# Hybrid state-space, attention and expert layer on one core: who makes the low parts of six weight slots, and where two high parts stand

## The chip, the cores and the metric

The kernel runs on one core of one Trainium2 chip. The metric is the device time of one execution in microseconds (us); several executions are timed and the median is given. Engines are named as in the profile: PE is the matrix engine, PEld its weight load, DVE VectorE, ACT ScalarE, POOL GpSimd, SP SyncE. An engine name with a q ("SPq") is that engine's queue of DMA issues.

## The reference, cut to what matters

The layer takes 512 tokens of width 1024. After a norm, one wide projection feeds a state-space group (`z`, `xbc`, `dt`) and an attention group (`q`, `k`, `v`, `f`); both results go through an output projection and a residual, then a routed mixture of 32 experts.

```
h = rmsnorm(x, norm_mix_w[l])
proj = h @ w_in[l]
z = proj[..., OFF_Z:OFF_XBC]
xbc = jax.nn.silu(causal_dwconv(proj[..., OFF_XBC:OFF_DT], conv_w[l], conv_b[l]))
...
y_ssm = rmsnorm(y_ssm * jax.nn.silu(z), ssm_norm_w[l])
...
y_att = rmsnorm(forgetting_attention(q, k, v, log_f), att_out_norm_w[l])
x = x + jnp.concatenate([y_ssm, y_att], axis=-1) @ w_out[l]
x = x + hierarchical_moe(rmsnorm(x, norm_ffn_w[l]), ...)
```

Everything is float32. The change concerns how the first columns of `w_in` and the tokens `x` are brought to PE.

## The kernel before, in words

**Passes and slots.** The two projections are done in 15 column blocks of 512 (`BLOCKS`), each in four passes, each pass in eight tiles (`pass_tile(n, k)`, k over the eight 128-row pieces of the contraction). Passes are numbered 0 to 59: 0 to 7 are the two blocks of `z`, 8 to 19 `xbc`, 20 to 35 `q` and `k`, 36 to 43 `v`, 44 to 59 the output projection. A block's eight pieces of weight, 128 x 512, are its *slots*, so slot i belongs to block i // 8: slots 0 to 7 are read by passes 0 to 3, slots 8 to 15 by passes 4 to 7.

**High and low parts.** A float32 product is made of three matrix products (`three`, lines 1110 to 1112): high by high, high by low, low by high. Each slot therefore goes through three steps: SP loads it into one of six buffers (`raw`, `load_weight_slot`, line 338); ACT copies it, rounded, into one of ten (`wh`, `high(i)`, line 786); DVE or POOL subtracts the copy from the original (`wl`, `weight_low`, line 261). I call these the slot's load, its *high* and its *low*. `low_engine` says which engine makes a low: odd slots DVE and even slots POOL, except for slots 50 to 97, which are all DVE's. The tokens go through the same steps in chunks c of 128 tokens, first unscaled for `z`: PE turns the chunk (`chunk_transpose`, line 1081), DVE multiplies by the norm weight (`chunk_mix`, line 1588), ACT makes the high (`chunk_high`, line 796), DVE the low (`chunk_low`, line 1600), each in two halves.

**What waits for what.** Each engine has one queue, worked off in the written order. The first tile of a slot waits on PE for the low (`low_made`). The load of slot i waits on SP for the low of slot i - 6, since it takes its buffer; the high of slot i, from 10 on, waits on ACT until slot i - 10 was read by the last pass of its block (`slot_read`). Within blocks, highs and lows are made behind the passes: `slots_after(n)` gives seven slots after the third pass of a block and one after the fourth, so slots 10 to 16 stand behind pass 2 and slot 17 behind pass 3. From pass 44 on they are made behind single tiles instead:

```
def slot_after(n, k):

    b, j = divmod(n, 4)
    i = b * KC + k + HL
    return [i] if j == 3 and i < NSLOT else []
```

where KC is 8, HL is 10 and NSLOT 120. The attention is dealt out in 32 steps over the tiles of passes 44 to 51 (`attention_steps`); N_SO is 44, N_AO 52.

**The order at the start.** ACT's order is written by hand: highs 0 and 1, chunk 0, highs 2 to 5, chunk 1, highs 6 and 7, then squares of the tokens (`x_square`) and chunks 2 and 3, `rstd`, highs 8 and 9, and the passes' results. On DVE: `chunk_mix(0)`, low 1, `chunk_low(0)`, lows 3 and 5, `chunk_mix(1)`, low 7, `chunk_low(1)`, then chunks 2 and 3, low 9, eight multiplications of the tokens by the norm (`normalise`, line 1607), the lows behind passes 2 and 3 (`lows_after`), and eight lows of the normalised tokens (`hTl`, line 1631). POOL makes lows 0 to 8 of the even slots (`lows(0, HL)`), a row of constants, two DMAs of a cleared table (lines 611 and 612), and then further lows (`lows(HL, LOW_BY_DVE)`). PE turns chunks 0 and 1, works pass 0, turns chunk 2, and turns chunk 3 in the middle of pass 1; in the middle of pass 2 it spreads the norm over the partitions (`rstd_rows`, line 1090), and between passes 4 and 5 it sums for `dt` and `f` (`step_sums`, line 1099).

Of the kernel before, what the change touches and what calls it, by code (L numbers as in the profile page):

```python
# [52 lines left out]
HL = 10  # L53
LOW_BY_DVE, LOW_BY_BOTH = 5 * 8 + HL, 11 * 8 + HL
# [5 lines left out]
N_Z, N_XBC, N_QK, N_V, N_SO, N_AO, N_END = 0, 8, 20, 36, 44, 52, 60  # L60
# [12 lines left out]
def attention_steps(n, k):  # L73

    first, end = ((max(0, i) * NSTEP + 53) // 54 for i in ((n - N_SO) * KC + k, (n - N_SO) * KC + k + 1))
    return range(min(first, NSTEP), min(end, NSTEP))
# [6 lines left out]
def hybrid_layer(nc, x, norm_mix_w, w_in, conv_w, conv_b, dt_bias, a_log, d_skip, ssm_norm_w, q_norm_w, k_norm_w,  # L83
# [7 lines left out]
    with ExitStack() as ctx:  # L91
# [17 lines left out]
        def sem(name):  # L109
            if name not in sems:  # L110
                sems[name] = ctx.enter_context(nc.semaphore(name))
            return sems[name]
# [126 lines left out]
        def slot_read(eng, i):  # L239

            b, k = divmod(i, KC)
            if k < KC - 1:
                eng.wait_ge(sem("slot_used"), b * (KC - 1) + k + 1)
            else:
                eng.wait_ge(sem("pass_done"), 4 * b + 4)

        def low_engine(what, i):

            if what == "w" and LOW_BY_DVE <= i < LOW_BY_BOTH:
                return "dve"  # L250
            return "dve" if i % 2 else "pool"

        def low_made(eng, what, i):

            by = low_engine(what, i)
            eng.wait_ge(sem(f"{what}_low_{by}"), sum(low_engine(what, k) == by for k in range(i + 1)))

        def low_part(eng, what, i, low, full, high):

            eng.wait_ge(sem(what + "_high"), i + 1)  # L260
            eng.tensor_tensor(low, full, high.bitcast(F32), ALU.subtract).then_inc(sem(f"{what}_low_{low_engine(what, i)}"), 1)  # L261

        def weight_low(eng, i):
            low_part(eng, "w", i, wl[:, i % HL, :], raw[:, i % RAW, :], wh[:, i % HL, :])

        def chunk_cols(c, half):
            return slice(half * KC // 2, (half + 1) * KC // 2), slice(c * P, (c + 1) * P)
# [15 lines left out]
# [5 lines that stand above are left out]
# [483 lines left out]
        def _(act):  # L771
# [9 lines left out]
            def high(i):  # L781

                act.wait_ge(sem(f"raw_in{i % RAW}"), 16 * (i // RAW + 1))
                if i >= HL:
                    slot_read(act, i - HL)
                act.activation(wh[:, i % HL, :], raw[:, i % RAW, :], ACT.Copy).then_inc(sem("w_high"), 1)  # L786

            def highs_after(n):
                for i in slots_after(n):
                    high(i)  # L790

            def chunk_high(c):
                for half in range(2):
                    k, t = chunk_cols(c, half)
                    act.wait_ge(sem("x_mixed"), 2 * c + half + 1)
                    act.activation(xTh[:, k, t], hTf[:, k, t], ACT.Copy).then_inc(sem("xT_high"), 1)

            def x_square(c):
                act.wait_ge(sem(f"x_in{c}"), 16)
                act.activation(zs[:, c, :], xin[:, c, :], ACT.Square, accum_out=ssq[:, c:c + 1]).then_inc(sem("x_squared"), 1)  # L800
# [5 lines left out]
            chunk_high(0)  # L806
            for i in range(2, 6):
                high(i)
            chunk_high(1)
            high(6)  # L810
            high(7)
            x_square(0)
            chunk_high(2)
            x_square(1)
# [9 lines left out]
            for n in range(N_Z, N_XBC):  # L824
                i = n - N_Z
# [79 lines left out]
            def y_square(c):  # L905
                act.wait_ge(sem("gated"), c + 1)
                act.activation(Pe[:, 0:2, :].rearrange("p a t -> p (a t)"), zs[:, c, :], ACT.Square, accum_out=yss[:, c:c + 1]).then_inc(sem("y_squared"), 1)
                act.wait_ge(sem("y_squared"), c + 1)
# [3 lines left out]
            for i in range(16):  # L912
                n = N_QK + i
# [14 lines left out]
            def y_high(k):  # L928
                act.wait_ge(sem("yT_scaled"), k + 1)
                if k == 0:  # L930
                    act.wait_ge(sem("gated"), TC)
                act.activation(m["syTh"][:, k, :], yTf[:, k % 2, :], ACT.Copy).then_inc(sem("yT_high"), 1)
# [17 lines left out]
            def heads_out(hp):  # L950

                act.wait_ge(sem("pv_done"), TC * hp + TC)
                act.activation(ayTh[:, hp, :], ps[7][:], ACT.Copy, scale=cvec[:, CV_ATT + hp:CV_ATT + hp + 1]).then_inc(sem("ay_high"), 1)
                if hp:
                    act.wait_ge(sem("ay_summed"), hp)
                else:
                    low_made(act, "yT", KC - 2)
                    low_made(act, "yT", KC - 1)
                act.activation(ysq[:], ps[7][:], ACT.Square).then_inc(sem("ay_squared"), 1)

            for i in range(8):
                n = N_V + i
                act.wait_ge(sem("pass_done"), n + 1)
                if i == 0:
                    act.wait_ge(sem("diag_done"), 4 * TC)
                    act.wait_ge(sem("y_skip"), TC)
                act.activation(V[:, i % 4, (i // 4) * BLK:(i // 4 + 1) * BLK], ps[n % 2][:], ACT.Copy).then_inc(sem("v_copied"), 1)
                for k in SSD_OUT.get(i, ()):
                    y_high(k)
                highs_after(n)  # L970
                if 2 <= i < 6:
                    y_square(i - 2)
                if i == 5:
                    rstd(yss[:], yln[:], rs_s[:], "y", DS)
                    act.wait_ge(sem("slots_cleared"), 32)
                    p_exp(0)
                    p_exp(1)

            for n in range(N_SO, N_AO):
                for k in range(KC):  # L980
                    for i in slot_after(n, k):
                        high(i)
                    for s in attention_steps(n, k):
                        if s + 1 < NSTEP:
                            p_exp(2 * s + 2)
                        pt_store(2 * s)
                        if s + 1 < NSTEP:
                            p_exp(2 * s + 3)
                        if s and s % TC == 0:
                            heads_out(s // TC - 1)  # L990
                    if n == N_AO - 1 and k == 0:
                        heads_out(NHP - 1)
            load_gate_up(act, 0, 0)
# [573 lines left out]
        def _(dve):  # L1567
# [291 lines left out]
            def heads_low(hp):  # L1859

                dve.wait_ge(sem("ay_high"), hp + 1)
                dve.wait_ge(sem("ay_squared"), hp + 1)
                dve.scalar_tensor_tensor(out=ayTl[:, hp, :], in0=ps[7][:], scalar=cvec[:, CV_ATT + hp:CV_ATT + hp + 1],
                                         in1=ayTh[:, hp, :].bitcast(F32), op0=ALU.mult, op1=ALU.subtract).then_inc(sem("ay_low"), 1)

            for n in range(N_V, N_SO):
                if n == N_V + 6:
                    p_scale(0)
                for k in SSD_OUT.get(n - N_V, ()):
                    yT_scale(k)  # L1870
                    if k % 2 == 0 and k:
                        output_low(dve, k - 1)
                if n == N_V + 5:
                    row_max(0)
                    row_max(1)
                if n == N_V + 6:
                    output_low(dve, KC - 1)
                lows_after(n)

            for n in range(N_SO, N_AO):  # L1880
                for k in range(KC):
                    for i in slot_after(n, k):
                        if low_engine("w", i) == "dve":
                            weight_low(dve, i)
                    for s in attention_steps(n, k):
                        if s + 1 < NSTEP:
                            row_max(2 * s + 2)
                            row_max(2 * s + 3)
                        pt_store(2 * s + 1)
                        if s + 1 < NSTEP:  # L1890
                            p_scale(s + 1)
                        if s and s % TC == 0:
                            heads_low(s // TC - 1)
                    if n == N_AO - 1 and k == 0:
                        heads_low(NHP - 1)
                if n == N_SO:
                    dve.wait_ge(sem("residual_in"), 16)
                    dve.wait_ge(sem("y_rstd"), 1)
                add_residual(n - N_SO)
# [197 lines left out]
```

## Time and profile before

| | us |
|---|---|
| median of 3 timed executions | 774.96 |
| lowest and highest of them | 772.83, 776.06 |
| the profiled execution, timed | 770.93 |
| its span in the trace | 769.3 |

The profile is one execution. "Busy" is the time in which an engine had an instruction in work; the idle time in front of an instruction is given with the work that ended it. Times in the trace are counted from the span's start, and about 1.6 us of the timed execution lie outside the span. Matrix products overlap, so the distance from one's start to the next one's start, not its own duration, is what it costs PE.

### The profile page before, as it was taken

To read this page: it belongs to the slowest core of one execution; us is meant where nothing else is said; L and a number is where in the kernel's file an instruction comes from. 1 tells how busy PE (TensorE), PEld (TensorE's weight loads), DVE (VectorE), ACT (ScalarE), POOL (GpSimd) and SP (SyncE) were. 2 spreads that over 40 slices of the span, in tenths; PEclk is the share of its full clock that TensorE was granted. 3 is DMA by queue.
4 is the path that set the end of the run, shared out by engine and by line. 5 is a ranking of instruction groups with operands and counts; after the bars stand their busy time and mean duration, and the time that the engine had idled before them with its cause. 6 is when DMAs were issued, how large, how long until landed. Compare 5 with 4: busy or idle time off the path is not lost.

```text
span 769.3 us, 10687 instructions
## 1 busy us (share of the span) xinstructions
PE 705.6 (92%) x3988; PEld 481.0 (63%) x3988; DVE 380.4 (49%) x758; ACT 279.4 (36%) x648; POOL 145.4 (19%) x126
## 2 busy tenths in 40 slices
PE   6999999999999999999999999978999778786973
PEld 5867888788788888666666688866434223232541
DVE  5876777775868724766776653481112111111210
ACT  4934643554454535544564432321212111121200
POOL 3413330430302102100120032011121211111110
PEclk9999999999999999999999999987999989898998
DMA  8333213330303123500110059797999999999991
GB/s 280 84 110 110 81 43 97 110 95 15 96 15 110 29 94 97 185 35 1 45 66 2 1 194 415 312 386 288 406 411 396 393 408 413 407 411 408 400 327 38
DMA packets 44038, 150.33 MB, mean 195 GB/s; under 512 B 11556, under 2 KB 11648, under 8 KB 32208
## 3 DMA queue, kind: packets, MB, share of 16 engines
q1 hardware_dynamic: 38384, 134.61, 45.7%
q0 software_dynamic: 4720, 8.70, 4.5%
q10 hardware_dynamic: 880, 6.30, 2.1%
q8 instruction: 34, 0.56, 0.3%
q14 instruction: 20, 0.16, 0.1%
HBM read 145.09 MB, written 12.88 MB: 205 GB/s over the span
## 4 chain that ended last, share of the span: by engine, by line
PE 65%; SPq 18%; DVE 6%; DMA 6%; ACT 3%; issue 2%; POOL 0%; POOLq 0%; ACTq 0%; DVEq 0%
PE bank L1110 13%; PE bank L1112 12%; PE bank L1111 12%; SPq L367 8%; SPq L395 5%; SPq L381 5%; DMA s_gu<-in_w_expert_up_dram 4%; PE bank L1513 4%; PE bank L1347 3%; PE bank L1319 2%; PE bank L1542 2%; PE bank L1489 2%; PE bank L1333 2%; DVE s_wl L261 2%; PE bank L1227 2%
## 5 line engine op out<-in xcount | busy, mean ns | idle before, releaser
L1513 PE MATMUL bank<-s_gu,s_xgT 128*64 128x512 f32 x352 | 86.5, 648 | 26.1 <-DMA s_gu<-in_w_expert_up_dram 26.1
L261 DVE TENSOR_TENSOR s_wl<-s_raw,s_wh 128x512 fp32r<-128x512 f32 x84 | 88.4, 1090 | 26.1 <-ACT s_wh L786 25.6
L786 ACT ACTIVATE s_wh<-s_raw 128x512 fp32r<-128x512 f32 x120 | 74.0, 630 | 40.9 <-PE bank L1112 18.4
L1513 PEld LDWEIGHTS bank<-s_gu,s_xgT 128*64 128x64 f32 x352 | 28.7, 149 | 83.0 <-issue 83.0
L1110 PE MATMUL bank<-s_wh,s_hTh 128*128 128x512 f32 x192 | 78.8, 410 | 0.0
L261 POOL TENSOR_TENSOR s_wl<-s_raw,s_wh 128x512 fp32r<-128x512 f32 x36 | 53.5, 1499 | 131.9 <-ACT s_wh L786 131.3
L1112 PE MATMUL bank<-s_wh,s_hTl 128*128 128x512 f32 x192 | 75.1, 391 | 0.0
L1111 PE MATMUL bank<-s_wl,s_hTh 128*128 128x512 f32 x192 | 74.8, 389 | 0.0
L2046 DVE COPY s_hidT<-bank 128x256 f32<-128x256 f32 x16 | 6.8, 424 | 116.2 <-PE bank L1522 116.2
L1542 PE MATMUL bank<-s_dn,s_hidT 128*64 128x512 f32 x256 | 58.5, 598 | 1.0 <-DVE s_hidT L2046 1.0
L940 ACT ACTIVATE s_Pe<-bank,s_nmax 128x128 f32<-128x128 f32 (+3 forms) x64 | 33.7, 526 | 53.6 <-DVE s_nmax L1840 53.6
L1041 ACT ACTIVATE s_sg<-bank,s_slot_scale 128x256 f32<-128x256 f32 x16 | 7.6, 474 | 124.7 <-PE bank L1513 104.1
L1111 PEld LDWEIGHTS bank<-s_wl,s_hTh 128*128 128x128 f32 x192 | 36.1, 188 | 8.3 <-issue 1.4
L1110 PEld LDWEIGHTS bank<-s_wh,s_hTh 128*128 128x128 f32 x192 | 36.1, 188 | 8.2 <-issue 1.4
L1112 PEld LDWEIGHTS bank<-s_wh,s_hTl 128*128 128x128 f32 x192 | 36.0, 188 | 7.8
L712 POOL DMA_INDIRECT out_dram<-s_yrow,s_slot_rows x16 | 25.2, 1576 | 82.5 <-DVE s_yrow L2052 57.3
L701 POOL DMA_INDIRECT s_xg<-x_rows,s_slot_rows x16 | 16.6, 1037 | 124.0 <-PE bank L1473 120.5
L1110 PE MATMUL bank<-s_hTh,s_wh 128*128 128x512 f32 x96 | 38.4, 400 | 0.0
L1112 PE MATMUL bank<-s_hTh,s_wl 128*128 128x512 f32 x96 | 37.5, 391 | 0.0
L1111 PE MATMUL bank<-s_hTl,s_wh 128*128 128x512 f32 x96 | 37.4, 390 | 0.0
L1542 PEld LDWEIGHTS bank<-s_dn,s_hidT 128*64 128x64 f32 x256 | 16.9, 136 | 30.5 <-issue 27.1
L2052 DVE TENSOR_SCALAR s_yrow<-bank,s_slot_scale 128x512 f32<-128x512 f32 x16 | 12.0, 751 | 48.2 <-PE bank L1542 48.2
(282 smaller groups left out, 1370.4 us busy)
## 6 DMA issues: line engine op xcount, KB each, us to landing
s_gu<-in_w_expert_gate_dram SPq DMA_DIRECT2D x30, 1024.0 KB, 24.5
s_dn<-in_w_expert_down_dram SPq DMA_DIRECT2D x28, 1024.0 KB, 24.1
s_gu<-in_w_expert_up_dram SPq DMA_DIRECT2D x28, 1024.0 KB, 25.3
s_raw<-in_w_in_dram SPq DMA_DIRECT2D x88, 256.0 KB, 3.4
s_raw<-in_w_out_dram SPq DMA_DIRECT2D x32, 256.0 KB, 3.7
s_xin<-in_x_dram SPq DMA_DIRECT2D x4, 512.0 KB, 5.9
s_zs<-in_x_dram SPq DMA_DIRECT2D x1, 2048.0 KB, 10.0
s_gu<-in_w_expert_gate_dram ACTq DMA_DIRECT2D x2, 1024.0 KB, 10.6
```

The source lines that it names most:

```text
L261: eng.tensor_tensor(low, full, high.bitcast(F32), ALU.subtract).then_inc(sem(f"{what}_low_{low_engine(what, i)}"), 1)
L367: sp.dma_start(m[f"gu{b}"][:, half, which, :, :].rearrange("p k f -> p (k f)"), src).then_inc(sem(f"gu_in{b}"), 16)
L381: sp.dma_start(m[f"gu{p % NGU}"][:, half, which, rows, :], src).then_inc(sem(f"late_up_in{p}_{part}" if which else f"gu_in{p % NGU}"), 16)
L395: sp.dma_start(m[f"dn{b}"][:, half, :, :].rearrange("p k n -> p (k n)"), src).then_inc(sem(f"dn_in{b}"), 16)
L712: pool.indirect_dma_start(out=out[:, :], out_offset=bass.IndirectOffsetOnAxis(ap=slot_rows[:, p:p + 1], axis=0), in_=m["yrow"][:, j, :], i ...
L786: act.activation(wh[:, i % HL, :], raw[:, i % RAW, :], ACT.Copy).then_inc(sem("w_high"), 1)
L940: act.activation(Pe[:, v % 3, 0:n], ps[4 + v % 3][:, 0:n], ACT.Exp, bias=nmax[:, v:v + 1], accum_out=rsum[:, v:v + 1]).then_inc(sem("p_exp ...
L1110: pe.matmul(dst, ah, bh, start=start, stop=False)
L1111: pe.matmul(dst, ah, bl, start=False, stop=False)
L1112: return pe.matmul(dst, al, bh, start=False, stop=stop)
L1513: last = pe.matmul(ps[j][r, :].rearrange("p (w f) -> p w f", w=2), m["xgT"][:, j, k, r], gu[:, half, :, k, :], start=(k == 0), stop=(k == ...
L1542: last = pe.matmul(ps[6 + nb][r, :], m["hidT"][:, j, at:at + CAP], dn[:, half, q, nb * BLK:(nb + 1) * BLK], start=(q == 0), stop=(q == 1))
```

## The change

Three edits. `low_engine` gives slots 10 to 15 all to DVE. On ACT, highs 6 and 7 are moved in front of the second chunk's highs. In the loops of ACT and DVE over passes 44 to 51, the parts of a slot are made behind the attention's step instead of in front of it, in the first tile of pass 44.

```
         def low_engine(what, i):
 
-            if what == "w" and LOW_BY_DVE <= i < LOW_BY_BOTH:
+            if what == "w" and (HL <= i < HL + 6 or LOW_BY_DVE <= i < LOW_BY_BOTH):
                 return "dve"
             return "dve" if i % 2 else "pool"
...
             for i in range(2, 6):
                 high(i)
-            chunk_high(1)
             high(6)
             high(7)
+            chunk_high(1)
             x_square(0)
...
+            def tile_highs(n, k):
+                for i in slot_after(n, k):
+                    high(i)
+
...
             for n in range(N_SO, N_AO):
                 for k in range(KC):
-                    for i in slot_after(n, k):
-                        high(i)
+                    highs_last = n == N_SO and k == 0
+                    if not highs_last:
+                        tile_highs(n, k)
                     for s in attention_steps(n, k):
...
+                    if highs_last:
+                        tile_highs(n, k)
...
+            def tile_lows(n, k):
+                for i in slot_after(n, k):
+                    if low_engine("w", i) == "dve":
+                        weight_low(dve, i)
+
...
                 for k in range(KC):
-                    for i in slot_after(n, k):
-                        if low_engine("w", i) == "dve":
-                            weight_low(dve, i)
+                    lows_last = n == N_SO and k == 0
+                    if not lows_last:
+                        tile_lows(n, k)
                     for s in attention_steps(n, k):
...
+                    if lows_last:
+                        tile_lows(n, k)
```

On ACT the first place is the head of the program. `s_wh` are highs of weight slots, `s_xTh` the highs of a chunk of tokens, `s_zs,s_ssq` the squares.

```order
 L786 ACTIVATE s_wh<-s_raw 128x512 x2
 L796 ACTIVATE s_xTh<-s_hTf 128x4x128 x2
-L786 ACTIVATE s_wh<-s_raw 128x512 x4
+L786 ACTIVATE s_wh<-s_raw 128x512 x6
 L796 ACTIVATE s_xTh<-s_hTf 128x4x128 x2
-L786 ACTIVATE s_wh<-s_raw 128x512 x2
 L800 ACTIVATE s_zs,s_ssq<-s_xin 128x1024
```

The two highs of slots 6 and 7 now follow that of slot 5 directly, and the second chunk's two halves stand behind them; nothing else on ACT has another place.

On DVE the place is the one behind the norm of the tokens. First the kernel before: `s_hTf` are the tokens multiplied by the norm, `s_wl` the lows of weight slots, `s_hTl` the lows of the tokens.

```order
L1622 TENSOR_SCALAR s_sq<-s_ident,s_rx 128x128 x4
L261 TENSOR_TENSOR s_wl<-s_raw,s_wh 128x512
L1607 TENSOR_TENSOR s_hTf<-s_hTf,bank 128x512 x8
L261 TENSOR_TENSOR s_wl<-s_raw,s_wh 128x512 x4
L1631 TENSOR_TENSOR s_hTl<-s_hTf,s_hTh 128x512 x8
```

The same place of the changed kernel, whose lines stand seven lower:

```order
L1629 TENSOR_SCALAR s_sq<-s_ident,s_rx 128x128 x4
L261 TENSOR_TENSOR s_wl<-s_raw,s_wh 128x512
L1614 TENSOR_TENSOR s_hTf<-s_hTf,bank 128x512 x8
L261 TENSOR_TENSOR s_wl<-s_raw,s_wh 128x512 x7
L1638 TENSOR_TENSOR s_hTl<-s_hTf,s_hTh 128x512 x8
```

Four lows (slots 11, 13, 15 and 17) have become seven (10 to 15 and 17), in front of the tokens' lows. On POOL the row of lows behind the table's two DMAs is three shorter, so that it begins with slot 16; the rows behind it are the same. PE's and SP's orders are the same.

## Rows read from the trace of the kernel before

**Rows 1.** The page: the span, and busy time of each engine (share of the span, instructions).

```profile
span 769.3 us, 10687 instructions
PE 705.6 (92%) x3988; PEld 481.0 (63%) x3988; DVE 380.4 (49%) x758; ACT 279.4 (36%) x648; POOL 145.4 (19%) x126
```

**Rows 2.** PE's waits over the whole span: us in total, times, longest.

```profile
PE bank L1513 <- DMA s_gu<-in_w_expert_up_dram: 26.1, 6, 5.8
...
PE bank L1110 <- DVE s_wl L261: 1.7, 1, 1.7
...
PE bank L1110 <- POOL s_wl L261: 1.0, 1, 1.0
```

**Rows 3.** Timeline of PE: start, duration, what, count, [idle before and what ended it].

```profile
15.65 0.40 PE L1112 MATMUL bank<-s_wh,s_xTl 128*128 128x512 f32 x1
17.00 0.49 PE L1110 MATMUL bank<-s_wh,s_xTh 128*128 128x512 f32 x1 [0.95 <-POOL s_wl L261]
...
18.49 1.04 PE L1081 MATMUL bank<-s_ident,s_xin 128*128 128x128 f32 x8
...
39.32 0.39 PE L1112 MATMUL bank<-s_wh,s_xTl 128*128 128x512 f32 x1
41.41 0.50 PE L1110 MATMUL bank<-s_wh,s_xTh 128*128 128x512 f32 x1 [1.70 <-DVE s_wl L261]
```

**Rows 4.** Timeline of ACT, same columns.

```profile
8.98 2.62 ACT L786 ACTIVATE s_wh<-s_raw 128x512 fp32r<-128x512 f32 x4 [0.28 <-DMA s_raw<-in_w_in_dram]
13.85 1.23 ACT L796 ACTIVATE s_xTh<-s_hTf 128x512 fp32r<-128x512 f32 x2 [2.25 <-DVE s_hTf L1588]
14.98 1.14 ACT L786 ACTIVATE s_wh<-s_raw 128x512 fp32r<-128x512 f32 x2
...
35.54 3.22 ACT L786 ACTIVATE s_wh<-s_raw 128x512 fp32r<-128x512 f32 x6
```

**Rows 5.** Timeline of DVE, same columns.

```profile
11.63 1.58 DVE L261 TENSOR_TENSOR s_wl<-s_raw,s_wh 128x512 fp32r<-128x512 f32 x1
...
13.13 1.27 DVE L1588 TENSOR_TENSOR s_hTf<-bank,s_cvec 128x512 f32<-128x512 f32 x2
...
17.42 2.15 DVE L1600 SCALAR_TENSOR_TENSOR s_xTl<-bank,s_cvec,s_xTh 128x128 fp32r<-128x128 f32 x8
...
36.72 4.63 DVE L261 TENSOR_TENSOR s_wl<-s_raw,s_wh 128x512 fp32r<-128x512 f32 x1 [2.31 <-ACT s_wh L786]
...
45.63 4.90 DVE L1631 TENSOR_TENSOR s_hTl<-s_hTf,s_hTh 128x512 fp32r<-128x512 f32 x8
```

**Rows 6.** The page's costliest groups: all lows of weight slots on DVE.

```profile
L261 DVE TENSOR_TENSOR s_wl<-s_raw,s_wh 128x512 fp32r<-128x512 f32 x84 | 88.4, 1090 | 26.1 <-ACT s_wh L786 25.6
```

**Rows 7.** Timeline of POOL.

```profile
11.00 1.66 POOL L261 TENSOR_TENSOR s_wl<-s_raw,s_wh 128x512 fp32r<-128x512 f32 x1
...
36.42 0.60 POOL L612 DMA_DIRECT2D slots<-s_slot_init  x1
37.03 3.76 POOL L261 TENSOR_TENSOR s_wl<-s_raw,s_wh 128x512 fp32r<-128x512 f32 x3
```

**Rows 8.** Loads of slots 6 and 7: issue duration (ns), first and last start; landing.

```profile
L338 SPq DMA_DIRECT2D s_raw<-in_w_in_dram x2: 327/328/328, 7.3 to 8.4; - x2
...
DMA to landing us min/median/max: 3.8/4.0/4.3
```

**Rows 9.** Loads of token chunks 2 and 3, the same columns.

```profile
L412 SPq DMA_DIRECT2D s_xin<-in_x_dram x2: 432/432/433, 8.8 to 9.3; - x2
...
DMA to landing us min/median/max: 5.8/6.2/6.6
```

**Rows 10.** Chain of work that ended last, up to 46 us: start, duration, what.

```profile
4.23 6.71 DMA s_raw<-in_w_in_dram
...
17.49 0.23 PE bank L1111
```

**Rows 11.** Timeline of SP: its first load of expert weights.

```profile
456.20 1.01 SPq L395 DMA_DIRECT2D s_dn<-in_w_expert_down_dram  x2
```

## The prediction

> **What bounds the kernel now.** I read the page first: PE is busy for 92% of the span of 769.3 us [rows 1]. Then the list of PE's waits: 26.1 us go to expert weights in the last third, and among the passes just two waits are for the low of a weight slot, one for POOL (1.0 us) and one for DVE (1.7 us) [rows 2]. The timeline of PE puts them at 17.00, the first tile of slot 6, and at 41.41, the first tile of slot 11 [rows 3]. In an unbroken row the chain gives one product 0.23 us [rows 10], so a tile of three takes 0.69. Measured from start to start, the first wait costs 17.00 - (15.65 + 0.23) = 1.12 us and the second 41.41 - (39.32 + 0.23) = 1.86 us.
>
> Both lie on the chain that ended last. Behind them each pass, its highs and its lows follow PE's own progress, and the first load of expert weights stands on SP behind pass 51, at 456.20 [rows 11], so the DMA stream of the last third starts when PE lets it. What PE saves in the first 45 us should reach the end.
>
> Why the two lows are late: high 6 stands on ACT behind the second chunk's highs, and there ACT sat idle for 2.25 us until the chunk's product with the norm weight came [rows 4]. That product came from DVE right behind low 5, which ran from 11.63 for 1.58 us [rows 5], its load having landed at 4.23 + 6.71 = 10.94 [rows 10]. In the middle, low 11 on DVE began at 36.72 and took 4.63 us, to 41.35 [rows 5], while POOL made lows 10, 12 and 14 without a gap, 37.03 to 40.79, 1.25 each [rows 7]. A subtraction of the same shape on DVE, the tokens' lows, takes 4.90 / 8 = 0.61 us with POOL idle [rows 5]. So some 4.0 of the 4.63 us were DVE standing still until POOL was through.
>
> **The change, part by part.**
>
> *The third edit* does nothing. Pass 44 is the first of its block (44 = 4 x 11), so `slot_after(44, 0)` is empty; there is no high or low to put behind the step, and the orders of ACT and DVE don't differ there. 0 us.
>
> *Highs 6 and 7.* Four highs, 2 to 5, end at 8.98 + 2.62 = 11.60 [rows 4]. The loads of slots 6 and 7 are issued at 7.3 and 8.4 and land after 3.8 to 4.3 us, so by 12.7 at the latest [rows 8]. Two highs cost 1.14 us in a row or 0.63 alone: high 7 ends between 12.8 and 13.3. The second chunk's first half is ready at 13.13 + 0.64 = 13.8 [rows 5]; the two highs fit into ACT's idle 2.25 us and delay nothing. If that cover were gone, each microsecond by which slot 7 lands after 13.2 would push the chunk's highs by as much.
>
> POOL's low 4 ends at 11.00 + 1.66 = 12.66 [rows 7]; low 6 can follow at once and ends at 13.9, where PE wants it at 15.88. What is late next is DVE. Low 5 waits there from 11.63 and came through 0.55 us after low 4 ended. If POOL goes on without a gap, as at 37.03, low 5 ends at 13.9 + 0.6 = 14.5 instead of 13.2. PE wants slot 5 at 15.88 - 0.69 = 15.19, so that costs nothing by itself. Behind it on DVE stand the chunk's product (1.27 us, to 15.8), low 7 (0.6, to 16.4; PE wants it at 16.57) and the chunk's lows (2.15, to 18.5). These ended at 17.42 + 2.15 = 19.57 before, and the third chunk's product follows them directly. Its tokens have landed by 9.3 + 6.6 = 15.9 [rows 9], and PE, which turned them at 18.49 [rows 3], turns them 1.1 earlier. So DVE's row of chunks, on which the norm and everything on ACT up to high 10 hang, moves forward by 1.0 us in this worse case, and by PE's 1.12 where low 5 gets through. I take **1.0 us**, since the rows at 36.72 and 37.03 are the nearest to a POOL without gaps.
>
> The Trainium skill ("SBUF — State Buffer", section "SBUF: two separate sides") says that a DVE instruction with two SBUF inputs and a GpSimd instruction take turns on a shared port pair, and that whichever starts first keeps it for its whole length. By that, low 11, which began 0.31 us ahead of POOL's low 10, would have been through by 37.4; the rows show it 0.56 us behind POOL's third low, so the measurement decides here. By the page low 5 would not be delayed, and the sum would be 0.1 us larger.
>
> *Lows 10 to 15.* High 10 ends at 35.54 + 0.63 = 36.17, five more follow at 0.52 each [rows 4]; moved by 1.0 they end at 35.2 to 37.8. DVE is idle there (2.31 us ahead of low 11). POOL has its second table DMA until 36.42 + 0.60 = 37.02 [rows 7], now 36.0, and then a single low, 16, which must await a load that itself awaits low 10. What DVE pays for a low with a DMA issue of POOL's beside it no row shows alone; I bound it by holding low 10 until 36.0. For the rest the lower end is 0.61, the mean of all 84 lows 1.09 [rows 6], and the dearest with one POOL low beside it 1.58. Nearest is 0.61, since POOL has nothing there to read. Then lows 10 to 15 end at 36.6 to 39.7. PE wants slot 11 at 39.55 - 1.0 = 38.55, slot 10 0.69 earlier, and slot 15 four tiles later, at 41.3; lows come at least 1.2 us ahead. The second wait goes wholly: **1.86 us**.
>
> Behind the six stand low 17 and the tokens' lows on DVE. The loads of slots 16 and 17 wait on SP for lows 10 and 11, which come at 36.6 and 37.2 instead of 38.3 and 41.35, so these too come earlier; the tokens' lows are wanted by pass 8, three passes on. Three lows fewer on POOL gain nothing of their own: its next row waits for pass 6.
>
> *Sum:* 1.0 + 1.86 = 2.9 us. The span goes from 769.3 to 766.4, the profiled execution from 770.93 to 768.1. The median of the timed runs, 774.96, lies 4.0 above that execution; off it the same 2.9 give **772.1 us**, 0.37% less. Half a per cent, 3.9 us, is about what a measurement of this kernel can tell from no change: its three runs lie 3.2 us apart.
>
> **The rivals.**
>
> *Six lows in a row at the contended price.* If DVE pays for each what low 5 paid, 1.58, low 15 ends at 36.0 + 9.5 = 45.5, 4.2 us after PE wants it; 1.0 + 1.86 - 4.2 makes the kernel 1.3 us slower, 776.3. The place is slot 15's first tile, and the change turns to a loss from 1.36 us a low ((41.3 + 2.86 - 36.0) / 6). For it speaks low 11's 4.63; against it, that this needs POOL subtracting all the while, and it has one low left there. At the mean, 1.09, low 15 is 1.2 late and the gain 1.7: 773.3.
>
> *One of the two waits stays.* Slot 7 may land late, or the chunk's lows come just in time, so that PE waits for tokens in place of slot 6; then 1.9 us remain, 773.1. Against it speak the 0.5 to 1.0 us of room for slot 7 and the chunk's lows due at 18.5, of which pass 1 needs the first half, at 17.5, when it starts at about 18.1.
>
> *It doesn't arrive.* The last third waits 26.1 us for expert weights [rows 2]; if the DMA's pace there were set by something other than its start, the time would stay at 775.0. Against it speaks that the stream begins behind pass 51.
>
> **How the numbers follow.** The forecast gets 0.72, a wait that stays (or the mean price) 0.14, no arrival 0.08, the contended price 0.06. The time is that of the likeliest, 772.1. The range takes in the rivals up to 775.0 and the runs' own scatter, about 1 us of a median of three, and below the forecast twice this scatter: 769.6 to 775.5. The forecast stands 1.0 us short of half a per cent; scatter carries it over the line about one time in four, so faster gets 0.20. Slower by over 3.9 us needs a price of 2 us a low or more, 0.04. The rest, 0.76, is within half a per cent.
>
> **What would show it.** Right: PE's list of waits has no line for a low of a weight slot; POOL's low 6 stands directly behind low 4, and low 5 on DVE ends near 14.5 (or near 13.2, as the page has it); lows 10 to 15 take some 0.61 us each and end by 39.7; SP's first expert load is issued near 453.3 instead of 456.20. Wrong: a wait of PE on the chunk's lows in pass 1, a wait at slots 12 to 15, or a first expert load 2.9 us earlier with an unchanged end.

## The result, and the profile after

The changed kernel takes 768.04 us (median of five runs, 767.77 to 769.45) against 774.93 for the kernel before (772.51 to 776.06): ratio 0.9929, 95% interval 0.9907 to 0.9952. It is faster by 0.7%, where 772.1 us was forecast, with 769.6 as the low end of the range. The prediction was wrong. The profiled execution of the changed kernel takes 768.04 us too, and that is 2.9 us less than the 770.93 of the one before, just what the sum had said. Both numbers have to be explained.

First the page of the changed kernel, its span and PE's busy time, which answer to [rows 1].

```profile
span 766.3 us, 10687 instructions
...
PE 705.7 (92%) x3988; PEld 481.8 (63%) x3988; DVE 376.4 (49%) x761; ACT 279.4 (36%) x648; POOL 141.9 (19%) x123
```

PE's waits, the list of the whole span (us in total, times, longest), against [rows 2]:

```profile
PE bank L1520 <- DMA s_gu<-in_w_expert_up_dram: 25.9, 6, 5.8
PE bank L1088 <- DMA s_xin<-in_x_dram: 3.3, 2, 1.7
...
PE bank L1326 <- ACT s_Pe L940: 1.5, 1, 1.5
```

No line is left for a low of a weight slot. The wait for expert weights is as long as before, so its start moved and not its length. The third line is a wait in pass 44, which matters below.

The timeline of the changed kernel (start, duration, what, count, idle before and what ended it), by engine: PE, ACT, POOL, DVE and SP. PE's lines stand seven lower than before.

```profile
15.89 1.03 PE L1088 MATMUL bank<-s_ident,s_xin 128*128 128x128 f32 x8
...
40.46 3.65 PE L1106 MATMUL bank<-s_hTf,s_wdtf 128*32 128x256 f32 x32
...
8.60 3.31 ACT L786 ACTIVATE s_wh<-s_raw 128x512 fp32r<-128x512 f32 x5 [0.27 <-DMA s_raw<-in_w_in_dram]
12.27 0.63 ACT L786 ACTIVATE s_wh<-s_raw 128x512 fp32r<-128x512 f32 x1 [0.36 <-DMA s_raw<-in_w_in_dram]
13.47 1.23 ACT L796 ACTIVATE s_xTh<-s_hTf 128x512 fp32r<-128x512 f32 x2 [0.56 <-DVE s_hTf L1595]
...
9.31 4.68 POOL L261 TENSOR_TENSOR s_wl<-s_raw,s_wh 128x512 fp32r<-128x512 f32 x3 [2.43 <-ACT s_wh L786]
...
33.63 0.61 POOL L612 DMA_DIRECT2D slots<-s_slot_init  x1
...
11.30 1.54 DVE L261 TENSOR_TENSOR s_wl<-s_raw,s_wh 128x512 fp32r<-128x512 f32 x1 [0.17 <-ACT s_wh L786]
12.76 1.28 DVE L1595 TENSOR_TENSOR s_hTf<-bank,s_cvec 128x512 f32<-128x512 f32 x2
...
33.62 3.70 DVE L261 TENSOR_TENSOR s_wl<-s_raw,s_wh 128x512 fp32r<-128x512 f32 x6 [1.79 <-ACT s_wh L786]
...
39.59 4.89 DVE L1638 TENSOR_TENSOR s_hTl<-s_hTf,s_hTh 128x512 fp32r<-128x512 f32 x8
...
453.42 1.01 SPq L395 DMA_DIRECT2D s_dn<-in_w_expert_down_dram  x2
```

Read it in three steps. **The front**: highs 6 and 7 end at 12.90, in the gap that ACT had before the chunk's highs; POOL makes lows 2, 4 and 6 in a row, and PE turns the third chunk of tokens at 15.89 instead of 18.49 [rows 3], 2.60 us earlier. **The middle**: DVE makes lows 10 to 15 in one row, 3.70 / 6 = 0.62 us each, and is done at 37.32. PE begins the step sums (the 32 small products behind the early passes) at 40.46; in the trace of before they begin at 45.05, so PE is 4.59 us earlier there. **The end**: the first load of expert weights is issued at 453.42 instead of 456.20 [rows 11], just 2.78 us earlier. Between 45 and 453 us, 4.59 - 2.78 = 1.81 us were given back. The stretch that gave them back is in pass 44. Busy time by engine (with counts), granted clock (1.00 is 2.4 GHz, 0.50 is 1.2 GHz), DMA share and GB/s, first of the changed kernel:

```profile
core 0: us, PE busy (x) PEld busy (x) DVE busy (x) ACT busy (x) POOL busy (x), PEclk, DMA share, GB/s
...
318.30:321.80 3.50, 3.50 (x12) 2.16 (x14) 1.74 (x5) 1.53 (x5) 0.00 (x0) 0.51 1.02 392
```

The kernel before, over the part that holds its wait and the work behind it:

```profile
316.00:328.00 12.00, 10.85 (x63) 6.08 (x63) 8.67 (x20) 5.66 (x18) 0.00 (x0) 1.00 0.90 324
```

The changed kernel's PE ran at 1.2 GHz for nearly all of its 3.5 us, behind the wait of 1.5 us for ACT (`s_Pe`, line 940); the stretch begins 2.0 us after that wait ended (316.35). The profiled execution of before had the same kind of wait, 1.2 us long and ended at 320.65, and stayed at 2.4 GHz. All twenty profiles of this case sort by this stretch: from the step sums to the first expert load the eleven without it (`before`, `c_before` and others) need 410.3 to 411.9 us, the nine with it 413.0 to 414.2. So the two profiles agree with the forecast by luck: 4.6 us of early gain met 1.8 us of lower clock in the changed kernel's execution, which is none the less a usual one for it (768.04 us, its median), while the one of before, at 770.93, is among the fastest that kernel has.

### The profile page after: what moved, and what is told of

Same layout as the page of the kernel before. It is cut to its first block, busy times and chain, and to the rows that moved or that the text cites. A ratio compares the mean times of both kernels' runs of the same rounds, so it can differ in the third digit from the quotient of the medians.

```text
span 766.3 us, 10687 instructions
## 1 busy us (share of the span) xinstructions
PE 705.7 (92%) x3988; PEld 481.8 (63%) x3988; DVE 376.4 (49%) x761; ACT 279.4 (36%) x648; POOL 141.9 (19%) x123
## 4 chain that ended last, share of the span: by engine, by line
PE 66%; SPq 18%; DMA 6%; DVE 5%; ACT 2%; issue 2%; POOL 0%; POOLq 0%; ACTq 0%; DVEq 0%
PE bank L1117 14%; PE bank L1119 13%; PE bank L1118 13%; SPq L367 8%; SPq L395 5%; SPq L381 5%; PE bank L1520 4%; DMA s_gu<-in_w_expert_up_dram 4%; PE bank L1354 3%; PE bank L1326 2%; PE bank L1549 2%; PE bank L1496 2%; PE bank L1340 2%; PE bank L1234 2%; PE bank L1330 1%
## 5 line engine op out<-in xcount | busy, mean ns | idle before, releaser
L1520 PE MATMUL bank<-s_gu,s_xgT 128*64 128x512 f32 x352 | 86.8, 650 | 25.9 <-DMA s_gu<-in_w_expert_up_dram 25.9
L261 DVE TENSOR_TENSOR s_wl<-s_raw,s_wh 128x512 fp32r<-128x512 f32 x87 | 84.6, 1012 | 24.4 <-ACT s_wh L786 24.1
L261 POOL TENSOR_TENSOR s_wl<-s_raw,s_wh 128x512 fp32r<-128x512 f32 x33 | 50.1, 1532 | 130.6 <-ACT s_wh L786 130.1
```

Source lines behind the costliest of these rows:

```text
L1520: last = pe.matmul(ps[j][r, :].rearrange("p (w f) -> p w f", w=2), m["xgT"][:, j, k, r], gu[:, half, :, k, :], start=(k == 0), stop=(k == ...
```

## The experiments

Each run is timed against the kernel before on the same chip; "mean" is over the timed executions. In the five sets the kernel before has 133 executions, 770.36 to 776.35 us, with means from 772.95 to 773.24 (773.07 over all). The changed kernel, in the 18 executions of the result, `k_both` and `c_after`, has a mean of 768.28. The gain in the mean is thus 4.8 us. The expectations set two theories against each other; they are named where the numbers decide.

**Which edit does it.** `k_highs` has only the second edit, `k_lows` only the first, `k_both` these two without the third, and `c_before` is the kernel before unchanged.

```
# k_lows, and k_both
-            if what == "w" and LOW_BY_DVE <= i < LOW_BY_BOTH:
+            if what == "w" and (HL <= i < HL + 6 or LOW_BY_DVE <= i < LOW_BY_BOTH):
# k_highs, and k_both
-            chunk_high(1)
             high(6)
             high(7)
+            chunk_high(1)
```

> The kernel before, run as its own control. Theory A (the change takes two waits of 1.1 and 1.9 us out and no more, and the timed runs of before scatter): its median lies within 0.3% of the kernel before's in this call, and its profile again shows 769 to 770 us. Theory B (the waits also cost clock in most executions, and the one profiled before was a lucky one): some executions list a span of 771 to 774 us with a lower granted clock than 0.970, and the profile may show half-clock stretches of PE that the first one had not.

> Only highs 6 and 7 moved in front of the second chunk's highs. Theory A: 1.0 to 1.1 us less than before (ratio 0.9986), the wait at slot 6 gone, the wait at slot 11 still 1.7 us. Theory B (each wait costs its length and then some clock): 2 to 4 us less, ratio 0.995 to 0.997.

> Only lows 10 to 15 given to DVE. Theory A: 1.9 us less than before (ratio 0.9976), the wait at slot 11 gone, the one at slot 6 still 1.0 us. Theory B: 3 to 4 us less, ratio 0.995 to 0.996.

> Both, without the third edit. The third edit is empty by the orders, so this is the changed kernel again: ratio to before as measured for it, 0.9907 to 0.9952, under either theory. Theory A would have it closer to 0.996 when repeated; theory B at 0.992 to 0.994.

Measured: `c_before` 773.2 us, 0.9995 (0.9979 to 1.001); `k_highs` 771.56, 0.9971 (0.9953 to 0.9988); `k_lows` 772.31, 0.998 (0.9963 to 0.9997); `k_both` 767.59, 0.9923 (0.9902 to 0.9945). The third edit adds nothing. The executions of `c_before` span 769.1 to 773.4 us at granted clocks of 0.964 to 0.968, as theory B allowed, so the first profile of the kernel before was a lucky one. In the mean the second edit alone gives 1.9 us, the first alone 1.3, both together 5.2: more than their sum. `k_lows` fits theory A and not B (0.996 lies outside its interval), `k_both` B and not A (0.996 lies outside here too), and `k_highs` rules out neither. Each edit moves its own place: in `k_highs` the third chunk is turned at 16.89, and the way from there to the step sums stays 26.4 us long; in `k_lows` it is turned at 18.54. The profile of `k_lows` shows why its share was small there. Its timeline of PE and the busy time by stretch:

```profile
16.87 0.50 PE L1110 MATMUL bank<-s_wh,s_xTh 128*128 128x512 f32 x1 [2.01 <-POOL s_wl L261]
```

```profile
18.10:21.50 3.40, 3.40 (x13) 2.91 (x12) 3.03 (x10) 0.92 (x2) 0.00 (x0) 0.50 0.35 51
```

PE came to slot 6 earlier than in [rows 3] and stood idle for 2.01 us instead of 0.95; low 6 came at about the same time, 16.87 against 17.00. Soon behind this wait, from 18.10, PE ran at 1.2 GHz for 3.4 us, and the way from slot 6 to the fourth chunk took 1.64 us longer (16.87 to 23.62, against 17.00 to 22.11). The wait at slot 6 has no length of its own: it ends when the low is there, and swallows whatever PE gained in front of it. `k_highs` still has the other wait, in its list of PE's waits:

```profile
PE bank L1110 <- DVE s_wl L261: 1.6, 1, 1.6
```

**Do the two waits cost clock?** `f_both` is the kernel before, with products that nobody reads put in front of the two late tiles, so that PE is busy while it would wait. `w_idle` is the changed kernel with a new wait of some 4 us at slot 11 (for lows of the tokens that are wanted much later), and `w_fill` is the same wait with 17 unread products in front.

```
# f_both, on the kernel before
+                def busy(bank, at, count):
+                    for r in range(count):
+                        pe.matmul(ps[bank][:], xTh[:, 0, 0:P], wh[:, at, :], start=True, stop=True)
+                if n == 0 and k == 6:
+                    busy(4, 0, 5)
+                if n == 4 and k == 3:
+                    busy(3, 9, 8)
# w_idle, on the changed kernel (w_fill: busy(3, 9, 17) in front of the wait)
+                if n == 4 and k == 3:
+                    pe.wait_ge(sem("hT_low"), 2)
```

> The changed kernel again. Both theories: 5 to 6 us less than before in the median, granted clock mostly 0.967 or more, and pass 0 ending on PE between 15.5 and 17 us, depending on when PE's products go from 0.43 to 0.23 us apart.

> The kernel before with matrix products that nothing uses: 5 in front of the tile of slot 6 and 8 in front of that of slot 11, so that PE works while it waits. The lows come no earlier, so the two waits' own cost stays. Theory A2 (the change gains its two waits, which are longer in most executions than in the one profiled, and nothing by the clock): no gain over before, ratio 0.999 to 1.001. Theory B2 (idle PE in the first 45 us also costs clock behind it): 1 to 2 us less than before, ratio 0.9975 to 0.9985, a narrower spread, and the granted clock of its executions nearer to the changed kernel's.

> The changed kernel with a wait of some 4 us put on PE in front of slot 11's tile (for the second of the tokens' lows). Theory A2: 4 us more than the changed kernel. Theory B2: 5.5 to 6 us more, and a half-clock stretch of PE right behind the wait in the profile.

> The same wait, with 17 matrix products that nothing uses in front of it, so that PE is busy for all but a little of it. Theory A2: the same time as with the idle wait. Theory B2: 1.5 to 2 us less than with the idle wait, 4 us more than the changed kernel, no half-clock stretch behind it.

Measured: `c_after` (the changed kernel again) 767.71 us, 0.994 (0.9918 to 0.9963); `f_both` 772.62, 1.0007 (0.9992 to 1.0021); `w_idle` 775.47, 1.0032 (1.0014 to 1.0051); `w_fill` 772.7, 0.9991 (0.9978 to 1.0005). The granted clocks of `c_after`, expected mostly at 0.967 or more, are 0.962 to 0.968. With both waits of the kernel before filled nothing is gained, as theory A2 has it: that they cost clock behind them in most executions is not borne out. A longer wait does. `w_idle`, its wait and the busy time behind it:

```profile
PE bank L1117 <- DVE s_hTl L1640: 3.6, 1, 3.6
```

```profile
40.60:47.40 6.80, 5.37 (x13) 4.22 (x14) 4.99 (x9) 0.00 (x0) 0.00 (x0) 0.50 0.40 144
```

And `w_fill` over the same part of the program:

```profile
34.00:44.00 10.00, 10.00 (x45) 8.07 (x44) 8.51 (x15) 3.87 (x8) 1.52 (x2) 1.00 0.74 241
```

PE stood idle for 3.6 us, up to 42.03; its clock fell within this wait, at 40.6, and stayed at 1.2 GHz for 6.8 us, 5.4 of them with work. The same delay with a busy PE kept 2.4 GHz here and cost 2.8 us less, 772.7 against 775.47 (1.5 to 2 were expected by theory B2).

**Does an early microsecond arrive as one?** `d4`, `d7`, `d11` and `d15` delay the changed kernel in pass 4 by 4, 7, 11 and 15 unread products of 0.23 us, without a wait.

```
+                if n == 4 and k == 3:
+                    for r in range(4):
+                        pe.matmul(ps[3][:], xTh[:, 0, 0:P], wh[:, 9, :], start=True, stop=True)
```

> The changed kernel, delayed on PE by 4 matrix products that nothing uses in front of slot 11's tile (0.23 us each, 0.92 us, no wait). Theory A2 (time put in or taken out early arrives at the end as it is): the changed kernel plus 0.9 us, 768.9 in the mean. Theory D (the clock's later half-speed stretches stand on the clock's own grid, so what arrives depends on where the work stands on it): plus 0.9 us and anything from -0.5 to +2 us, with spread and granted clock changing from one delay to the next.

> The same with 7 products, 1.61 us. Theory A2: the changed kernel plus 1.6 us, 769.8. [...]

> The same with 11 products, 2.53 us. Theory A2: the changed kernel plus 2.5 us, 770.7. [...]

> [...] Theory A2: the changed kernel plus 3.5 us, 771.6. [...]

Measured: `d4` 770.67 us, 0.9976 (0.9961 to 0.9991); `d7` 771.44, 0.9988 (0.9972 to 1.0003); `d11` 772.56, 1.0 (0.9979 to 1.0021); `d15` 772.05, 0.9991 (0.9974 to 1.0008). Above the changed kernel's mean of 768.28 the delays of 0.92, 1.61, 2.53 and 3.45 us cost 2.6, 3.2, 4.0 and 4.0 us, each to within about 1 us. The first 0.9 us costs 2.6, so theory A2 is out for `d4` and `d7`; between `d11` and `d15` the means are alike, and the excess of `d15`, 0.5 us, is not clear of noise. A short delay at 40 us thus changes something later, by some 1.5 us. The profile of `d4` has a stretch at 1.2 GHz in pass 44 again. Its timeline, ACT, DVE and PE:

```profile
316.57 0.63 ACT L786 ACTIVATE s_wh<-s_raw 128x512 fp32r<-128x512 f32 x1 [0.63 <-DMA s_raw<-in_w_out_dram]
318.29 0.47 ACT L940 ACTIVATE s_Pe<-bank,s_nmax 128x256 f32<-128x256 f32 x1 [1.09 <-DVE s_nmax L1850]
...
317.23 0.69 DVE L261 TENSOR_TENSOR s_wl<-s_raw,s_wh 128x512 fp32r<-128x512 f32 x1 [1.06 <-ACT s_wh L786]
317.84 0.75 DVE L1850 TENSOR_REDUCE s_nmax<-bank 128x1 f32<-128x256 f32 x2
...
318.91 0.91 PE L1329 MATMUL bank<-s_kT,s_qT 64*128 64x384 f32 x2 [1.86 <-ACT s_Pe L940]
```

Busy time by stretch behind it, `d4` first, then `c_after`, the changed kernel without a delay, whose wait ended at 316.99:

```profile
320.90:324.30 3.40, 3.40 (x12) 2.07 (x12) 1.70 (x5) 1.48 (x5) 0.00 (x0) 0.50 1.03 404
```

```profile
317.00:324.30 7.30, 7.30 (x44) 4.32 (x45) 4.69 (x12) 3.21 (x11) 0.00 (x0) 1.00 0.98 357
```

A high and a low of a weight slot stand in front of the row maximum and the exponential that PE waits for, and the high itself stood 0.63 us for its load. That wait is followed by 3.4 us at 1.2 GHz in `d4` and by none in `c_after`, whose wait was 1.5 us, as long as the one in the changed kernel's own profile, which did have such a stretch. The length of the wait alone does not decide it: `d11` waited 1.74 us there and kept its clock.

**With pass 44's wait filled or shortened.** `g_before`, `g_after` and `g_d7` are the kernel before, the changed one and `d7` with seven unread products where PE waits in pass 44. `m_after` is the changed kernel with the high and low of slot 97, those seen above, moved behind the attention's first step. The third edit means to do this, but it moves `slot_after(44, 0)`, which is empty; the parts that stand there come from the end of pass 43.

```
# g_before, g_after, g_d7
+                    if v == 4:
+                        for r in range(7):
+                            pe.matmul(ps[5][:], m["syTh"][:, 0, 0:P], wh[:, 8, :], start=True, stop=True)
# m_after, on ACT (and on DVE with lows_after in place of highs_after)
-                highs_after(n)
+                if n < N_SO - 1:
+                    highs_after(n)
...
                     if highs_last:
-                        tile_highs(n, k)
+                        highs_after(N_SO - 1)
```

> The kernel before with the same 7 products in pass 44. Theory A2: no gain, ratio 0.999 to 1.001. Theory D: 0.8 to 2 us less than before (half or more of its executions have the stretch), ratio 0.9975 to 0.999, and its spread narrows.

> The changed kernel with 7 matrix products that nothing uses where PE waits 1.5 to 1.9 us for ACT in pass 44 (before the scores of unit 4). Theory A2: no gain, 767.7 to 768.5. Theory D (behind that wait PE falls to half speed for 3.4 us in part of the executions, at 1.8 us each): 0 to 1 us less in the mean, no execution above 770, and no half-clock stretch near 320 us in the profile.

> The changed kernel delayed by 7 products (1.61 us) in pass 4, and the same 7 products in pass 44. Theory A2: as the delay alone, 771.5 in the mean. Theory D: the delayed kernel's profile had the stretch at 319.7 us; with PE busy there it goes, and the mean falls to the changed kernel's plus 1.6 us, 769.5 to 770.3.

> The changed kernel with slot 97's high and low, which stand behind pass 43, moved behind the attention's step in the first tile of pass 44: what the third edit does to the empty slot of that tile. Theory A2: the wait of 1.5 to 1.9 us in pass 44 shrinks or goes, 1 to 1.9 us less than the changed kernel, 766 to 767. Theory D: that and the stretch behind it, in the mean 2 to 3 us less, 765 to 766.

Measured: `g_before` 772.33 us, 0.9992 (0.998 to 1.0004); `g_after` 767.68, 0.9935 (0.9922 to 0.9949); `g_d7` 769.91, 0.9956 (0.994 to 0.9973); `m_after` 766.76, 0.9923 (0.9905 to 0.994). In the mean `g_d7` (769.70) is 1.8 us faster than `d7` (771.48), and 1.85 above `g_after` (767.85), for a delay of 1.61: with the wait filled a delay costs about what it is. `g_after` itself is only 0.4 below the changed kernel's mean, within the noise. `g_before` gains only 0.6, less than theory D's 0.8 to 2 and not clear of noise either, though its runs lie closer together (771.24 to 773.64). `m_after` has the lowest mean here, 766.82, 1.0 below `g_after` on the same chip; its interval overlaps those of the changed kernel, so against that one the gain is likely, not certain. Its wait in pass 44 is gone. PE's waits from 300 to 345 us, `m_after` and then `c_after`:

```profile
PE bank L1327 <- ACT s_Pe L940: 0.2, 1, 0.2
```

```profile
PE bank L1326 <- ACT s_Pe L940: 1.5, 1, 1.5
```

**PE at full speed earlier.** `u_before` and `u_after` are the two kernels with eight small unread products at the start, so that PE reaches 2.4 GHz before the first tiles.

```
+            def early(count):
+                for r in range(count):
+                    pe.matmul(ps[4][:, 0:P], ones[:], ones[:], start=True, stop=True)
...
+            early(3)
```

> The kernel before with 8 small matrix products that nothing uses while PE waits for its first inputs (3 before the norm weight, 2 before chunk 0, 3 before chunk 1), so that PE comes to full speed earlier. Theory E (the wait at slot 6 swallows whatever PE gains in front of it): PE's products are 0.23 us apart earlier, but pass 0 still ends at 18.2 to 18.3 us and the wait at slot 6 is longer, 2 us or more; no gain, or a loss where PE falls to half speed behind the longer wait. Theory A (the wait costs a fixed 1.1 us): pass 0 ends about 1 us earlier.

> The same products in the changed kernel. Theory E: with the wait at slot 6 gone the earlier full speed arrives, pass 0 ends at 15.3 to 15.7 us instead of 15.65 to 16.9, and pass 5 the same 0.5 to 1 us earlier. Theory A: the same as before, about 1 us in both kernels.

Measured: `u_before` 773.69 us, 1.0005 (0.999 to 1.002); `u_after` 768.64, 0.9945 (0.9928 to 0.9963). `u_before` in its timeline of PE and the busy time behind:

```profile
17.83 0.80 PE L1116 MATMUL bank<-s_wh,s_xTh 128*128 128x512 f32 x1 [2.56 <-POOL s_wl L261]
```

```profile
17.40:20.80 3.40, 2.97 (x8) 2.29 (x9) 2.99 (x9) 0.58 (x2) 0.37 (x1) 0.50 0.51 70
```

The kernel before turned the faster start into a longer wait at slot 6, 2.56 us idle instead of 0.95, again with a stretch at 1.2 GHz, which here began within the wait. The half to one microsecond that was to arrive in `u_after` did not: in its profile the third chunk is turned at 15.93 and the step sums begin at 40.48, early for the changed kernel, but in pass 44 PE then waits 2.4 us for ACT, with 3.4 us at 1.2 GHz from 318.2. The high that this wait hangs on stood 1.13 us for its load. This is one execution; the mean (768.81) shows no gain.

## Why the prediction was wrong

**The step that failed** is the sum, 1.0 + 1.86 = 2.9 us, set off the median: "off it the same 2.9 give 772.1". The term of 1.0 us for highs 6 and 7 was too small; it measures 1.9. And the gain that one profiled execution shows was carried over to a median of three, as if the 4.0 us between the two were not part of the question. The miss is 772.1 - 768.04 = 4.1 us. It splits, in means, into 774.96 - 773.07 = 1.9 us, by which the three runs shown lay above what 133 executions give, most likely chance; 1.0 us by which the early gain was mis-sized; 0.9 us that arrive on top of the early gain; and 0.2 us between the changed kernel's mean and its median in the result (rounded, 4.0). The range was too narrow as well: twice the "about 1 us" of scatter below the forecast would end at 770.1, its stated end is 769.6, and the three runs alone were 1.9 us off.

**Highs 6 and 7: the mechanism was right, the term too small.** 1.0 us was taken. The third chunk is turned at 18.49, 18.53, 18.50 and 18.54 in four profiles with the old front (`before`, `c_before`, `g_before`, `k_lows`). In thirteen with the new front it is turned at 15.85 to 17.18, 16.64 in the mean; among them are `k_highs`, and `w_idle`, `w_fill`, `d4` to `d15` and `g_d7`, which differ from the changed kernel only behind this place. Kernels with products added in front of it (`f_both`, `u_before`, `u_after`) are left out. The gain is 1.3 to 2.7 us, 1.9 in the mean. The fault was to read the wait's length, 1.12 us, as the gain. Where low 6 sets the time, an execution in which PE reaches full speed late shows a short wait: PE's products go from 0.43 to 0.23 us apart at some 13.6 us in the profile of [rows 3], 13.0 in `c_before`, 12.0 in `g_before` and 11.3 in `k_lows`, and are 0.23 apart from the first tile on in `u_before`; PE's idle time at slot 6 is 0.95, 1.25, 1.75, 2.01 and 2.56 us.

**Lows 10 to 15: right.** 1.86 us was taken. From the third chunk's turn to the step sums the kernel before needs 45.05 - 18.49 = 26.56 us, and the changed one 40.46 - 15.89 = 24.57, the same to 0.01 in `c_after`, `g_after`, `m_after` and `k_both`: 1.99 us. The lows took 0.62 us each as forecast, and POOL's DMA issue of 0.61 us beside the first of them, at 33.63, cost nothing: no low needed to be held for it. The rival with six lows at the contended price is out, and so is the wait that stays.

**Low 5: the value taken was wrong, at no cost.** Low 6 stands directly behind low 4 on POOL, as said, but low 5 ran from 11.30 to 12.84, amid POOL's row from 9.31 to 13.99, and not at its end, 14.5. There DVE's low came through between two of POOL's, unlike at 36.72 to 41.35 in [rows 5, 7], where low 11 stood until POOL's third was done. The Trainium skill ("SBUF — State Buffer", section "SBUF: two separate sides") has each instruction keep the shared port pair until it ends; this row agrees with that, the earlier one does not, and no run here shows what tells them apart.

**The third edit: right, 0 us**; `k_both` without it is as fast as the changed kernel. What it aimed at is worth about 1 us, as `m_after` shows.

**Does it arrive?** It does: from the first expert load to the end all twenty profiles need 312.6 to 314.4 us, wherever that load stands between 451.3 and 460.3, so the rival that had the pace of the expert weights set otherwise is out. In the two profiles first compared the load comes 2.78 us earlier and the span ends 3.0 us earlier, with 25.9 us of waits there against 26.1. But it does not arrive one for one. The early gain is 1.9 + 2.0 = 3.9 us, the gain in the mean 4.8 (95% interval 4.2 to 5.3), between the filled kernels 772.36 - 767.85 = 4.5 (3.9 to 5.1, so that here the excess is not clear of noise). What is shown is that in pass 44 PE waits for ACT, that this is followed by some 3.4 us at 1.2 GHz in a part of the executions, nine of the sixteen profiles in which the wait stands as it was, and that filling it removes the excess of `d7`. What decides whether the stretch comes is not shown: the changed kernel has it in one profile and not in `c_after`. Executions also differ behind that: `c_before` passes the three milestones at 18.53, 45.07 and 456.20, as before did, and its span is 770.6 us, 1.3 longer.

That the two edits alone give 3.2 us and together 5.2 can be looked at through the granted clock, which stands on record for every execution. The span times the granted clock is an estimate of its length with the lower clock taken out; it charges half of every half-speed stretch, also where PE has nothing to do. By it `k_highs` and `k_lows` are 1.6 us each below the kernel before on their chip and `k_both` 3.2 (each to within 0.6 to 1.1), so there the two edits add up. The changed kernel, over its 18 executions, is 4.1 below (740.7 against 744.8, to within 0.7), near the early gain of 3.9, and the 0.7 us left of the 4.8 is time at the lower clock. This points to the clock for what goes beyond the early gain; it does not show in which stretches, and filling both early waits in `f_both` gained nothing.

## What to carry to other kernels

A wait on a tile that is made off the engine's own chain ends when that tile is there, however early the engine comes: here it grew from 0.95 to 2.56 us as PE got faster in front of it. Size its removal by what the end of the wait would become, over several executions, not by how long one profile shows the engine standing there. One profiled execution can lie microseconds off the median through stretches at the lower clock, so compare milestones (here the third chunk's turn, the step sums, the first expert load) before the span, and expect that a short wait can cost more than its length: in nine of sixteen profiles the wait in pass 44 was followed by a stretch at the lower clock. And look up which instruction stands in front of the late one before moving any: the third edit moved an empty list, and moving the parts that stood there, as `m_after` does, made the kernel with the lowest mean here.

## What the hardware showed that was not expected

- Within 3.6 us of idle, PE's clock fell to 1.2 GHz and stayed there for 6.8 us; with the wait filled it did not fall there (`w_idle` 775.47 us, `w_fill` 772.7). The Trainium skill ("TensorE: Matmul & The Clock Gate", section "HAM oscillation — how this bites in real kernels") has idle gaps bring the clock down, and this agrees.
- Shorter waits are followed by 3.4 us at 1.2 GHz too, in some executions: 2.01 us in `k_lows`, 1.5 us in the changed kernel's profile, but not in that of `c_after` with an equal wait.
- An added delay of 0.92 us cost 2.6 us, and one of 3.45 us cost 4.0, each to within about 1 us.
- The same two engines with the same operation took turns in one place (DVE's low of 1.54 us amid POOL's three, 1.56 in the mean), while in another DVE stood until POOL's whole row was done (4.63 us).
